# Side work in a chunked recurrence: moved between slots of its rounds, and two masking instructions joined

## The chip, the cores and the metric

One core of a Trainium2 chip runs the whole program in one launch. The metric is the time on the device in microseconds (us), the median of several runs. The names of the engines: TensorE (PE) multiplies, VectorE (DVE), ScalarE (ACT) and GpSimd (POOL) work element by element, SyncE (SP) starts most of the weight loads.

## The reference, cut to what matters

Two blocks of a language model are applied to 512 tokens of width 1024 in f32. The first block has two layers (a sliding-window attention and an RWKV-7 mixer, each followed by a convolutional FFN), the second has three attention branches, gates and a gated FFN. The change touches only the recurrence of the RWKV-7 mixer and what prepares and finishes its operands:

```
wl    = w0[dirn] + tanh(xw @ w1[dirn]) @ w2[dirn]
decay = exp(-exp(-softplus(-wl) - 0.5))
a     = sigmoid(a0[dirn] + (xa @ a1[dirn]) @ a2[dirn])
kd    = k * (1 + (a - 1) * k_a)
# for every head, 64 x 64 state, forward (dirn 0) and backward (dirn 1):
sa    = state @ (-kk)
state = state * decay + sa * (kk * a) + v * kd
y     = state @ r
# then: y_f + y_b, normalised per head, * lnx_w + lnx_b, + bonus * v, * g
```

Here kk is k * k_k, normalised per head, and bonus is the sum over a head of r * kd * r_k. There are 16 heads of 64 channels.

## The kernel before, in words

Channels are cut into KT = 8 tiles of 128 channels (two heads, called h). Tokens are cut into NC = 8 chunks of C = 64, that is TT = 4 pairs of chunks. The recurrence runs 32 rounds, i = 4 j + c, with j the channel tile and c = 0 to 3 the pair of chunks. Each round handles both heads and both directions (the backward one takes the pairs in the opposite order). A 33rd pass finishes the last pair.

A round has two halves that are interleaved on all engines. The first half (`off`) belongs to round i and needs no state. TensorE forms the score matrices NT and A of each chunk (`scores`), DVE masks them (DT and D, then M), and the inverse of a triangular matrix is built by repeated squares and products: squares S1, S2, S3 and growing factors U2 to U6, with two merges Q1 and Q2. Each square is written by TensorE into PSUM and evicted by ACT (`ev`, L1118, L1120), and each U is added up by DVE (`add_u`, L1529). The second half (`seq`) belongs to round i - 1: for each of its two chunks q, TensorE reads the state (R), DVE adds the values (X, `add_values`, L1535), TensorE solves (SA, `solve`, L866), ACT evicts SA, TensorE makes the state products and the outputs (`advance_state`, L880), DVE forms the new state (`new_state`, L1540, two instructions) and ACT evicts the outputs.

Beside this runs side work, which prepares tile j + 1 and finishes tiles j - 1 and j - 2. It is put into named slots of the rounds; a slot is a place in an engine's program right behind a step of the first half. On DVE the function `spread` (L1468) holds the table: (c, slot) tells which piece runs there. The pieces that the text speaks of are these.

- `sigmoid` (L1026, ACT) evicts the LoRA products: sw0 and sw1 are decays, sa0 and sa1 are the a of the two directions.
- `k_a` (L1225, POOL, three instructions) waits for sa0 or sa1 and makes kd and kk * a.
- `decay_sums` (the scan, L1375), `chunk_sums` (three small instructions), `centre` (L1386) and `exclusive` (L1389), all DVE, make the running sums of the decays.
- `factor` (L1041, ACT) takes exponentials of those sums: er, ea, ei for each direction, and F.
- `a_` and `r_` (L1393, L1396, DVE) multiply ea and er into the left operands AR of the next tile; `b_k` (L1234, POOL, two instructions each) multiplies ei into the right operands BK.
- `y_centre`, `y_square` (L1436), `y_var`, `y_normed`, `y_out` (L1448) are DVE's part of the normalisation of tile j - 1; `shifted_bonus` (L1063, L1067, ACT) evicts its turned bonus (zt).
- `keep_bonus` (L1402, L1404, DVE) copies the bonus sums of tile j out of PSUM at c = 2; `z_gate` (L1406, DVE) multiplies the gate of tile j - 2.

TensorE's part of the side work writes one shared PSUM bank, PP[1]. It is issued behind the reading of the state (`aux`, L715), and TensorE waits until the bank has been read (`aux_left`, L735) ahead of the next state products, since these use the same bank. At c = 2, for j >= 2, `aux_gate` (L728) waits for keep_bonus and then issues two 512-column gate products ahead of the second solve; at c = 3 `aux_left` waits for zt ahead of the first state products and for y_out's result ahead of the second.

No planner sets this order: each engine runs its own list, written out by hand, strictly in order, and the engines meet at semaphores. The `Steps` objects count, for each engine and kind of work, the named steps in the order of lists such as `PRE_ACT` (L628) and `INV_DVE` (L638), so these lists must have the order in which the program issues the steps.

Of the kernel before, what the change touches and what calls it, by code (L numbers as in the profile page):

```python
# [15 lines left out]
P = 128  # L16
T = 512
D = 1024
# [133 lines left out]
def build(nc, ctx, x_in, mem_in, w_in, vec_in, row_in, const_in, small_in, x_spill, out):  # L152
# [474 lines left out]
    PRE_PE = ["ss", "sw0", "sa0", "sw1", "sa1"]  # L627
    PRE_ACT = ["ksq", "rn", "sw0", "sa0", "sw1", "sa1", "er0", "ea0", "ei0", "er1", "ea1", "ei1", "F"]  # L628
    PRE_DVE = ["mx", "kkn", "G0", "G1", "AR0", "AR1"]
# [7 lines left out]
    INV_ACT = two("S1", "S2", "S3", "T", "Q1", "Q2")  # L637
    INV_DVE = two("DT", "D", "M", "U2", "U3", "U4", "U5", "U6")  # L638
    INV_POOL = two("U1")
# [22 lines left out]
    PI, PJ, PX, PP = psum[0:2], psum[2:4], psum[4:6], psum[6:8]  # L662
    both_x, both_p = (banks[:, 1024 * k:1024 * k + 1024].rearrange("p (h b) -> p h b", h=2) for k in (2, 3))
    hf = lambda i: slice(64 * i, 64 * i + 64)
# [323 lines left out]
    def act_rwkv(act, link, copy_tiles):  # L988
# [86 lines left out]
        for i, (name, _) in enumerate(VARIANTS):  # L1075
# [10 lines left out]
            elif name == "rw_r":  # L1086
# [20 lines left out]
                copy(name, 7)  # L1107
                for n in ("er1", "ea1", "ei1", "F"):
                    factor(0, n)
# [3 lines left out]
        for i in range(ITERS + 1):  # L1113
# [20 lines left out]
            if off:  # L1134
                if c == 0 and more:
                    ksq(j + 1)
                if i == 0:
                    act.preload_act_table_set("natural_log_exp_and_others")
                if c == 1 and more:
                    sigmoid(j + 1, "sa0", PP[1])  # L1140
                if c == 2 and more:
                    sigmoid(j + 1, "sa1", PP[1])
                if c == 3 and j:
                    shifted_bonus(j - 1, PP[1])
                for h in range(2):
                    ev("S1", h, flat(R.P2[:, h, :, :]), 256)
                if i == 0:
                    act.activation(R.h_high[0], R.w1h, ACT.Copy).then_inc(h_high, 1)
                    w2_split(1)
            if seq:  # L1150
                solved(0)
            if off:
                for h in range(2):
                    ev("S2", h, flat(R.P4[:, h, :, :]), 256)
                if c == 3 and more:
                    factor(j + 1, "er1")
                for h in range(2):
                    ev("S3", h, flat(R.D[:, h, :, :]), P)
                if c == 0 and more:
                    norm_k(j + 1)  # L1160
                if c == 3 and more:
                    factor(j + 1, "ea1")
            if seq:
                outputs(0)
            if off:
# [13 lines left out]
                if c == 3 and more:  # L1179
                    factor(j + 1, "ei1")  # L1180
                    factor(j + 1, "F")
                for h in range(2):
# [3 lines left out]
                if c == 1 and more:  # L1186
                    sigmoid(j + 1, "sw1", PP[1])
            if seq:
                solved(1)
# [124 lines left out]
    def dve_rwkv(dve, link, move_values):  # L1314
# [76 lines left out]
        def a_(j, d):  # L1391
            ra.wait(dve, j, f"ea{d}")
            dve.scalar_tensor_tensor(R.AR[j % 2][d][:, :, 0, :], c8(ea[d]), -1.0, c8(kkn), ALU.mult, ALU.mult)  # L1393

        def r_(j, d):
            rd.inc(dve.tensor_tensor(R.AR[j % 2][d][:, :, 1, :], c8(er[d]), c8(R.r[:, j, :]), ALU.mult), f"AR{d}")  # L1396

# [62 lines left out]
        dve.wait_ge(*release[tiles_of["rw_r"][0]])  # L1460
        for d in range(2):
            a_(0, d)
            r_(0, d)
        wait_tile(dve, tiles_of["rw_g1"][-1])
# [3 lines left out]
        def spread(i, slot):  # L1468
# [20 lines left out]
            elif at_ == (1, "U5") and more:  # L1489
                centre(j + 1, 0)  # L1490
            elif at_ == (1, "U6") and more:
                exclusive(j + 1, 0)
            elif at_ == (2, "M") and prev:
# [5 lines left out]
            elif at_ == (2, "U4"):  # L1499
                if more:  # L1500
                    chunk_sums(j + 1, 1)
                if prev:
                    y_var(j - 1)
            elif at_ == (2, "U5"):
                if more:
                    centre(j + 1, 1)
                if j >= 2:
                    z_gate(j - 2, PP[1])
            elif at_ == (2, "U6") and more:
                exclusive(j + 1, 1)  # L1510
            elif at_ == (3, "M") and more:
                a_(j + 1, 0)
            elif at_ == (3, "U2") and more:
                r_(j + 1, 0)
            elif at_ == (3, "U3") and prev:
                y_normed(j - 1)
            elif at_ == (3, "U4") and more:
                a_(j + 1, 1)
                r_(j + 1, 1)
            elif at_ == (3, "U5") and prev:  # L1520
                y_out(j - 1, PP[1])
            if j == KT - 1 and c and slot in ("U2", "U5"):
                z_low(2 * c - 2 if slot == "U5" else 2 * c - 3) if slot == "U5" or c > 1 else None
        for i in range(ITERS + 1):
# [26 lines left out]
            if off:  # L1551
                p2.wait(dve, i, "NT")
                for h in range(2):
                    d2.inc(dve.tensor_tensor(R.NM[:, h, :, :], PJ[h][:, 0:P].unsqueeze(1).to_broadcast([P, 3, P]), below, ALU.mult),
                           f"DT_{h}")
                p2.wait(dve, i, "A")
# [26 lines left out]
            if seq:  # L1583
                new_state(1)
            if off:
                spread(i, "U6")
        y_bonus(KT - 1)
# [1354 lines left out]
```

## Time and profile before

| | |
|---|---|
| median of 3 runs | 2828.63 us (2822.2 to 2829.63) |
| profiled execution | 2827.91 us, its span 2826.1 us |
| PE, DVE, ACT, POOL busy over the span | 2700.9, 1453.3, 1257.5, 1133.8 us |
| mean granted TensorE clock | 0.992 |
| rounds of the recurrence | from about 778 to 1245 us |
| PE busy in 778 to 1245 us | 423.79 of 467 us |

The span runs from the first to the last instruction of the profiled execution. Busy time of an engine is the time in which an instruction of it runs; a wait in front of an instruction is idle time, and the profile names what ended it. Positions are microseconds from the start of the span.

### The profile page before, as it was taken

The numbers are of one execution on the slowest core, as the hardware profiler recorded it, in microseconds if no ns is written. First come the engines' busy times: TensorE is split into PE (matmuls) and PEld (weight loads), VectorE is DVE, ScalarE is ACT, GpSimd is POOL, SyncE is SP. The second block draws the span as 40 slices with busy tenths as digits, with TensorE's granted clock in tenths as the row PEclk, the third lists the DMA queues.
The fourth block names the chain that finished last, engine by engine and source line by source line (L and its number), as shares of the span: only waits on it lengthen the run. The fifth ranks groups of instructions, "written<-read, shape, count | busy, mean of one in ns | idle before, by whom it ended". The sixth has DMA issues, their size and how long they took to land.

```text
span 2826.1 us, 54935 instructions
## 1 busy us (share of the span) xinstructions
PE 2700.9 (96%) x23332; PEld 2152.8 (76%) x23332; DVE 1453.3 (51%) x2497; ACT 1257.5 (44%) x2264; POOL 1133.8 (40%) x666
## 2 busy tenths in 40 slices
PE   7999999989989999989999999899999999999999
PEld 5678888857777777777888877577777777788887
DVE  7946885067667777754888212702223324244410
ACT  5754443234565556544444325634444454422221
POOL 4234444534543333315444445043333533544443
PEclk9999999999999999999999999999999999999999
DMA  5112332322200000012332332032221322333322
GB/s 166 50 45 90 97 91 91 95 97 86 93 24 6 8 7 8 6 46 83 97 96 88 96 93 70 12 113 76 76 76 61 107 79 83 97 91 96 95 89 78
DMA packets 63459, 208.87 MB, mean 74 GB/s; under 512 B 11248, under 2 KB 11504, under 8 KB 62832
## 3 DMA queue, kind: packets, MB, share of 16 engines
q1 hardware_dynamic: 60704, 193.10, 22.1%
q0 software_dynamic: 1936, 10.91, 1.1%
q8 instruction: 186, 3.05, 0.4%
q10 hardware_dynamic: 576, 1.35, 0.2%
q14 instruction: 57, 0.47, 0.1%
HBM read 199.95 MB, written 4.19 MB: 72 GB/s over the span
## 4 chain that ended last, share of the span: by engine, by line
PE 86%; DVE 8%; ACT 3%; issue 2%; POOL 0%; DMA 0%; SPq 0%; DVEq 0%; ACTq 0%
PE banks L1673 22%; PE banks L1675 22%; PE banks L1674 22%; PE banks L780 6%; PE banks L789 1%; PE banks L1817 1%; DVE low L540 1%; PE banks L1865 1%; PE banks L1879 1%; ACT arena L1120 1%; PE banks L1854 1%; DVE arena L1533 1%; PE banks L846 1%; PE banks L1710 1%; DVE arena L2681 1%
## 5 line engine op out<-in xcount | busy, mean ns | idle before, releaser
L312 POOL TENSOR_TENSOR low<-arena,high 128x1024 fp32r<-128x1024 f32 (+1 forms) x376 | 877.0, 2333 | 1250.1 <-ACT high L303 1246.6
L1673 PE MATMUL banks<-high,high 128*128 128x512 f32 (+1 forms) x2752 | 1093.2, 397 | 35.5 <-POOL low L312 20.1
L1675 PE MATMUL banks<-high,low 128*128 128x512 f32 (+1 forms) x2752 | 1081.3, 393 | 0.0
L1674 PE MATMUL banks<-low,high 128*128 128x512 f32 (+1 forms) x2752 | 1081.2, 393 | 0.0
L303 ACT ACTIVATE high<-arena 128x1024 fp32r<-128x1024 f32 (+1 forms) x376 | 382.0, 1016 | 797.2 <-PE banks L1675 795.8
L1673 PEld LDWEIGHTS banks<-high,high 128*128 128x128 f32 x2752 | 519.7, 189 | 166.6 <-POOL low L312 18.1
L1675 PEld LDWEIGHTS banks<-high,low 128*128 128x128 f32 x2752 | 519.7, 189 | 120.3
L1674 PEld LDWEIGHTS banks<-low,high 128*128 128x128 f32 x2752 | 520.2, 189 | 118.2 <-issue 1.9
L2579 DVE TENSOR_TENSOR arena<-banks,arena 128x512 f32<-128x512 f32 x48 | 33.1, 691 | 424.9 <-PE banks L1675 423.7
L780 PE MATMUL banks<-arena 64*64 64x64 f32 x5632 | 207.5, 222 | 36.6 <-ACT arena L1120 31.4
L2710 DVE SCALAR_TENSOR_TENSOR arena<-arena 128x511 f32<-128x511 f32 x88 | 237.2, 2695 | 3.1
L780 PEld LDWEIGHTS banks<-arena 64*64 64x64 f32 x5632 | 182.5, 135 | 69.6 <-ACT arena L1120 40.4
L2734 DVE TENSOR_TENSOR arena<-banks,arena 128x512 f32<-128x512 f32 x132 | 91.3, 691 | 225.1 <-PE banks L1675 223.5
L540 DVE TENSOR_TENSOR low<-arena,high 128x512 fp32r<-128x512 f32 (+1 forms) x142 | 185.5, 1308 | 24.4 <-ACT high L534 23.1
L1120 ACT ACTIVATE arena<-banks 128x256 f32<-128x256 f32 (+2 forms) x384 | 138.5, 383 | 107.8 <-PE banks L780 55.2
L1533 DVE TENSOR_TENSOR arena<-banks,arena 128x128 f32<-128x128 f32 x320 | 85.5, 288 | 122.3 <-PE banks L780 121.4
L1280 POOL TENSOR_TENSOR arena<-arena 128x128 f32<-128x128 f32 x64 | 28.2, 461 | 268.4 <-DVE arena L1559 268.4
L534 ACT ACTIVATE high<-arena 128x512 fp32r<-128x512 f32 (+1 forms) x142 | 86.2, 609 | 42.5 <-DVE arena L1341 27.3
L2545 DVE SCALAR_TENSOR_TENSOR arena<-banks,arena 128x512 f32<-128x512 f32 (+1 forms) x44 | 41.2, 936 | 105.8 <-ACT arena L2037 98.8
L2053 ACT ACTIVATE arena<-banks 128x512 f32<-128x512 f32 (+2 forms) x48 | 27.8, 579 | 123.7 <-PE banks L1675 94.1
L2204 ACT ACTIVATE arena<-arena 128x512 f32<-128x512 f32 x44 | 27.8, 632 | 99.1 <-DVE arena L2710 99.0
L2197 ACT ACTIVATE arena<-arena 128x512 f32<-128x512 f32 x88 | 70.3, 799 | 0.0
(293 smaller groups left out, 2982.6 us busy)
## 6 DMA issues: line engine op xcount, KB each, us to landing
arena<-weights SPq DMA_DIRECT2D x302, 512.0 KB, 3.5
arena<-weights SPq DMA_DIRECT2D x48, 448.0 KB, 3.2
arena<-weights SPq DMA_DIRECT2D x28, 256.0 KB, 2.6
arena<-tables POOLq DMA_DIRECT2D x5, 448.0 KB, 3.6
arena<-x_t SPq DMA_DIRECT2D x4, 512.0 KB, 6.2
x_spill<-arena POOLq DMA_DIRECT2D x1, 2048.0 KB, 9.3
arena<-small_weights POOLq DMA_DIRECT2D x16, 128.0 KB, 2.8
arena<-x_spill POOLq DMA_DIRECT2D x1, 2048.0 KB, 9.1
```

The lines of the kernel that those rows point to most:

```text
L303: act.activation(wsplit[w % SPLITS][0][:, 0:n], ring[w % RING][:, 0:n], ACT.Copy).then_inc(w_high, 1)
L312: pool.tensor_tensor(lo[:, 0:n], ring[w % RING][:, 0:n], hi[:, 0:n].bitcast(F32), ALU.subtract).then_inc(w_low, 1)
L534: act.activation(dst[0], src((s0 + i) % 2), ACT.Copy).then_inc(act_high, 1)
L540: dve.tensor_tensor(dst[1], src((s0 + i) % 2), dst[0].bitcast(F32), ALU.subtract).then_inc(act_low, 1)
L780: mm = pe.matmul(bank[hf(p ^ flip), col + C * q:col + C * q + C], lhs(hf(p), q), rhs(hf(p), q), start=True, stop=True)
L1120: a2.inc(act.activation(dst, PJ[h][:, 0:n], ACT.Copy), f"{name}_{h}")
L1533: d2.inc(dve.tensor_tensor(u, PI[h][:, 0:P], u, ALU.add), f"U{s}_{h}")
L1673: pe.matmul(dst, hi[:, c], x[0], start=kt == 0, stop=False)
L1674: pe.matmul(dst, hi[:, c], x[1], start=False, stop=False)
L1675: mm = pe.matmul(dst, lo[:, c], x[0], start=False, stop=kt == kts_of[t] - 1)
L2710: dve.scalar_tensor_tensor(a[:, 0:T - 1], b[:, 1:T], vcol("conv_w", L * 132 + 88 + g * FT + i), a[:, 0:T - 1], ALU.mult, ALU.add).then_inc ...
L2734: dve.tensor_tensor(F.up[:, n % 2, :], bank_of(t), F.rs, ALU.mult).then_inc(up_scaled, 1)
```

## The change

ScalarE: at c = 2 the sigmoid sa1, and at c = 3 the shifted bonus, move from ahead of the S1 evictions to behind the S2 evictions. At c = 1 the sigmoid sa0 stays ahead of the S1 evictions. At c = 3 the factors move one place each: er1 from behind S2 to behind S3, ea1 from behind S3 to behind the T evictions (after ei1), and F from there to behind the Q1 evictions.

VectorE: exclusive(0) moves from the end of c = 1 to U4 of c = 2, and exclusive(1) from the end of c = 2 to U5 of c = 2. At c = 3, r_ now comes ahead of a_ in each direction: r_(0) at M, a_(0) at U2, r_(1) at U4, a_(1) at U5 ahead of y_out. The slot behind the new state at the end of a round is empty and is gone. The two DT instructions, one for each head with 3 x 128 results a partition, become one over both heads, which reads two PSUM banks.

```diff
-    PRE_ACT = ["ksq", "rn", "sw0", "sa0", "sw1", "sa1", "er0", "ea0", "ei0", "er1", "ea1", "ei1", "F"]
+    PRE_ACT = ["ksq", "rn", "sw0", "sa0", "sw1", "sa1", "er0", "ea0", "ei0", "er1", "ei1", "ea1", "F"]
-    INV_DVE = two("DT", "D", "M", "U2", "U3", "U4", "U5", "U6")
+    INV_DVE = ["DT"] + two("D", "M", "U2", "U3", "U4", "U5", "U6")
...
# ScalarE, round i
+                if c == 1 and more:
+                    sigmoid(j + 1, "sa0", PP[1])
                 if i == 0:
                     act.preload_act_table_set("natural_log_exp_and_others")
-                if c == 1 and more:
-                    sigmoid(j + 1, "sa0", PP[1])
-                if c == 2 and more:
-                    sigmoid(j + 1, "sa1", PP[1])
-                if c == 3 and j:
-                    shifted_bonus(j - 1, PP[1])
                 for h in range(2):
                     ev("S1", h, flat(R.P2[:, h, :, :]), 256)
...
                     ev("S2", h, flat(R.P4[:, h, :, :]), 256)
-                if c == 3 and more:
-                    factor(j + 1, "er1")
+                if c == 2 and more:
+                    sigmoid(j + 1, "sa1", PP[1])
+                if c == 3 and j:
+                    shifted_bonus(j - 1, PP[1])
                 for h in range(2):
                     ev("S3", h, flat(R.D[:, h, :, :]), P)
...
                 if c == 3 and more:
-                    factor(j + 1, "ea1")
+                    factor(j + 1, "er1")
...
                 if c == 3 and more:
                     factor(j + 1, "ei1")
-                    factor(j + 1, "F")
+                    factor(j + 1, "ea1")
                 for h in range(2):
                     ev("Q1", h, flat(R.P2[:, h, :, :]), 256)
...
+                if c == 3 and more:
+                    factor(j + 1, "F")
...
# VectorE: a_ now carries the step AR, and r_ the wait for er
-            elif at_ == (1, "U6") and more:
-                exclusive(j + 1, 0)
...
             elif at_ == (2, "U4"):
                 if more:
+                    exclusive(j + 1, 0)
                     chunk_sums(j + 1, 1)
...
                     centre(j + 1, 1)
+                    exclusive(j + 1, 1)
                 if j >= 2:
                     z_gate(j - 2, PP[1])
-            elif at_ == (2, "U6") and more:
-                exclusive(j + 1, 1)
             elif at_ == (3, "M") and more:
+                r_(j + 1, 0)
+            elif at_ == (3, "U2") and more:
                 a_(j + 1, 0)
-            elif at_ == (3, "U2") and more:
-                r_(j + 1, 0)
...
             elif at_ == (3, "U4") and more:
-                a_(j + 1, 1)
                 r_(j + 1, 1)
-            elif at_ == (3, "U5") and prev:
-                y_out(j - 1, PP[1])
+            elif at_ == (3, "U5"):
+                if more:
+                    a_(j + 1, 1)
+                if prev:
+                    y_out(j - 1, PP[1])
...
                 p2.wait(dve, i, "NT")
-                for h in range(2):
-                    d2.inc(dve.tensor_tensor(R.NM[:, h, :, :], PJ[h][:, 0:P].unsqueeze(1).to_broadcast([P, 3, P]), below, ALU.mult),
-                           f"DT_{h}")
+                d2.inc(dve.tensor_tensor(R.NM, both_j[:, :, 0:P].unsqueeze(2).to_broadcast([P, 2, 3, P]),
+                                         below.unsqueeze(1).to_broadcast([P, 2, 3, P]), ALU.mult), "DT")
```

Ahead of the rounds, where tile 0 is prepared, ei1 and ea1 change places on ScalarE, and r_ and a_ on VectorE.

## Rows read from the trace of the kernel before

**Rows 1.** Busy time in stretches: c = 2 and c = 3 of tile j = 5.

```profile
1106.89:1123.67 16.78, 15.55 (x433) 12.55 (x428) 13.00 (x34) 8.80 (x23) 5.62 (x6) 1.00 0.01 3
1123.67:1137.47 13.80, 12.15 (x400) 10.76 (x396) 12.03 (x29) 9.50 (x26) 6.77 (x6) 1.00 0.02 4
```

**Rows 2.** Waits in 778:1245: engine, line, waited-for; us, times, longest.

```profile
PE banks L780 <- DVE arena L1559: 3.8, 9, 1.0
...
PE banks L872 <- DVE arena L1538: 2.4, 7, 0.6
...
PE banks L789 <- DVE arena L1533: 2.0, 9, 0.4
```

**Rows 3.** Timeline, DVE, tile 4, edge and step c = 2: start, length.

```profile
1046.40 0.68 DVE L1389 TENSOR_TENSOR arena<-arena 128x512 f32<-128x512 f32 x1
...
1051.54 1.41 DVE L1436 TENSOR_TENSOR arena<-arena 128x512 f32<-128x512 f32 x1
...
1053.70 0.53 DVE L1550 TENSOR_TENSOR arena<-arena 128x128 f32<-128x128 f32 x1
1054.15 1.21 DVE L1375 TENSOR_TENSOR_SCAN arena<-arena 128x512 f32<-128x512 f32 x1
...
1057.20 0.15 DVE L1404 COPY arena<-banks 128x8 f32<-128x8 f32 x1
```

**Rows 4.** Timeline, PE, c = 2 of tile 4: start, length, idle before.

```profile
1047.56 0.39 PE L694 MATMUL banks<-lora_low,low 64*128 64x512 f32 x1
1047.79 0.39 PE L695 MATMUL banks<-high,w_low 64*128 64x512 f32 x1
1048.27 1.15 PE L780 MATMUL banks<-arena 64*64 64x64 f32 x32
...
1051.94 0.27 PE L888 MATMUL banks<-arena 64*64 64x64 f32 x1
...
1056.03 0.69 PE L789 MATMUL banks<-arena 64*64 64x64 f32 x32 [0.18 <-DVE arena L1533]
...
1057.86 1.12 PE L705 MATMUL banks<-arena 128*128 128x512 f32 x2
```

**Rows 5.** Timeline, ACT, c = 2 of tile 4: sigmoid sa1, later evictions.

```profile
1048.23 0.69 ACT L1032 ACTIVATE arena<-banks,arena 128x512 f32<-128x512 f32 x1 [1.23 <-PE banks L695]
...
1051.10 0.74 ACT L1120 ACTIVATE arena<-banks 128x256 f32<-128x256 f32 x2 [0.32 <-PE banks L780]
```

**Rows 6.** Timeline, POOL, c = 2 of tile 4: the three k_a instructions.

```profile
1049.83 1.22 POOL L1230 TENSOR_SCALAR arena<-arena 128x512 f32<-128x512 f32 x1
1051.13 1.27 POOL L1231 TENSOR_TENSOR arena<-arena 128x512 f32<-128x512 f32 x1
1052.48 1.60 POOL L1232 TENSOR_TENSOR arena<-arena 128x512 f32<-128x512 f32 x1
```

**Rows 7.** Timeline, PE, c = 3 of tile 4: S1, state products, solve.

```profile
1065.06 1.15 PE L780 MATMUL banks<-arena 64*64 64x64 f32 x32 [0.39 <-DVE arena L1559]
...
1068.73 0.27 PE L888 MATMUL banks<-arena 64*64 64x64 f32 x1
...
1074.39 0.45 PE L872 MATMUL banks<-arena 64*64 64x64 f32 x8 [0.30 <-DVE arena L1538]
```

**Rows 8.** Timeline, ACT, c = 3 of tile 4: er1, the Q1 evictions.

```profile
1068.17 0.71 ACT L1051 ACTIVATE arena<-arena 128x512 f32<-128x512 f32 x1
...
1072.93 0.66 ACT L1120 ACTIVATE arena<-banks 128x256 f32<-128x256 f32 x2 [0.62 <-PE banks L789]
```

**Rows 9.** Timeline, DVE, c = 3 of tile 4: r_ of direction 1.

```profile
1072.29 1.76 DVE L1396 TENSOR_TENSOR arena<-arena 128x512 f32<-128x512 f32 x1
```

**Rows 10.** Timeline, DVE, edge into c = 3: both DT instructions together.

```profile
1063.80 1.01 DVE L1554 TENSOR_TENSOR arena<-banks,arena 128x384 f32<-128x384 f32 x2
```

**Rows 11.** Line L1554 over the whole run: ns shortest/median/longest, first and last start.

```profile
L1554 DVE TENSOR_TENSOR arena<-banks,arena x64: 545/548/558, 779.1 to 1243.3; 128x384 f32<-128x384 f32 x64
```

**Rows 12.** Busy time in a stretch; third last column is the granted clock.

```profile
978.00:1005.00 27.00, 24.77 (x614) 19.70 (x606) 17.77 (x48) 13.47 (x34) 5.96 (x7) 0.81 0.01 3
```

More of the change, by code:

```diff
@@ L662, in build @@
     PI, PJ, PX, PP = psum[0:2], psum[2:4], psum[4:6], psum[6:8]
-    both_x, both_p = (banks[:, 1024 * k:1024 * k + 1024].rearrange("p (h b) -> p h b", h=2) for k in (2, 3))
+    both_j, both_x, both_p = (banks[:, 1024 * k:1024 * k + 1024].rearrange("p (h b) -> p h b", h=2) for k in (1, 2, 3))
     hf = lambda i: slice(64 * i, 64 * i + 64)
@@ L1107, in act_rwkv @@
                 copy(name, 7)
-                for n in ("er1", "ea1", "ei1", "F"):
+                for n in ("er1", "ei1", "ea1", "F"):
                     factor(0, n)
@@ L1392, in a_ @@
             ra.wait(dve, j, f"ea{d}")
-            dve.scalar_tensor_tensor(R.AR[j % 2][d][:, :, 0, :], c8(ea[d]), -1.0, c8(kkn), ALU.mult, ALU.mult)
+            rd.inc(dve.scalar_tensor_tensor(R.AR[j % 2][d][:, :, 0, :], c8(ea[d]), -1.0, c8(kkn), ALU.mult, ALU.mult), f"AR{d}")
         def r_(j, d):
-            rd.inc(dve.tensor_tensor(R.AR[j % 2][d][:, :, 1, :], c8(er[d]), c8(R.r[:, j, :]), ALU.mult), f"AR{d}")
+            ra.wait(dve, j, f"er{d}")
+            dve.tensor_tensor(R.AR[j % 2][d][:, :, 1, :], c8(er[d]), c8(R.r[:, j, :]), ALU.mult)
         def rkk(j):
@@ L1461, in dve_rwkv @@
         for d in range(2):
+            r_(0, d)
             a_(0, d)
-            r_(0, d)
         wait_tile(dve, tiles_of["rw_g1"][-1])
@@ L1584, in dve_rwkv @@
                 new_state(1)
-            if off:
-                spread(i, "U6")
         y_bonus(KT - 1)
```

## The prediction, written before the change was run

> **What bounds the kernel now.** I read in this order: the busy table and the slices of the page, busy time per stretch, who waited for whom, then the timeline of each engine through one tile. TensorE is busy 96% of the span, and the page's 40 slices show that only the stretch from about 778 to 1245 us, the recurrence, looks different: matmuls of 64x64, and all engines half busy. The change acts there alone (its edits ahead of the loop only reorder work that runs beside the last projections), so at most 467 us are touched. In the two steps where most of the change falls, c = 2 takes 16.78 us with PE busy for 15.55, c = 3 takes 13.80 with 12.15 [rows 1]. So PE is also the bound inside the steps, and what can be won is its idle time. Of that, over all 32 steps, DVE is named for 3.8 us before the first squares (waiting for D), 2.4 before the solve (waiting for X) and 2.0 before the merge (waiting for U4) [rows 2]. That is 8.2 us, 0.29% of the kernel, and it is the reader's first bound: whatever is lifted off DVE's edges can hardly give more. The rest of PE's idle time is waits for evictions that stay as they are.
>
> All positions below are those of the tile j = 4, whose steps c = 2 and c = 3 start near 1047 and 1064 us; tiles 1 to 6 repeat them to 0.02 us except where the clock was down. The sum is made against the profiled execution, 2827.9 us (span 2826.1 and 1.8 around it); the median of the runs is 2828.6.
>
> **Edge into c = 2: exclusive(0) leaves.** The sum takes 0.68 us, but its successor starts 0.60 later [rows 3], so 0.60 leaves the chain new_state, sum, DT, D. PE starts S1 at 1048.27; its last LoRA product started at 1047.79, 0.23 behind the one before it, and gives way after as long, so at 1048.02 PE is the bound again [rows 4]. Worth 0.25, not 0.60.
>
> **Sigmoid sa1 behind the S2 evictions.** PE must see sa1 before its state products (aux_left). Until now they start at 1051.94 without a stall [rows 4]. The first of the two evictions at 1051.10 is S2_1, about 0.38 of their 0.74 long, ready 0.25 earlier than there; the sigmoid then runs 1051.2 to 1051.9 (0.69 us) [rows 5] and PE goes on at about 1051.95. The 0.25 of the edge is eaten. From here PE runs without a gap to the merge at 1056.03, where it waited 0.18 for DVE [rows 4]: that 0.18 is the only further gain in reach, and it needs DVE to be earlier.
>
> **What else hangs on sa1.** POOL's three k_a instructions start at 1049.83 now [rows 6] and must wait for the sigmoid: they start at about 1051.95, 2.1 us later. POOL and DVE get in each other's way: y_square takes 1.41 us in the middle of them, against 0.68 for the same shape alone [rows 3], and POOL's last product takes 1.60 against 1.27 [rows 6]. Each started only when the other's instruction was over: y_square began at 1051.54, POOL's product ended at 1052.40, and 0.6 later y_square was done; new_state's second instruction took 0.53 against 0.29 until POOL's last ended at 1054.08 [rows 3, 6]. So I treat it as turns. (The Trainium skill, "SBUF — State Buffer", section "SBUF: two separate sides", says so of DVE instructions with two SBUF inputs against GpSimd: the one that starts first holds the shared port pair for its whole length. The trace agrees with the 1.41. By an even split of bandwidth instead, each turn would cost half of the other instruction and the price below would be about halved.)
>
> Played through with turns: y_square 1051.3 to 1052.0 alone; add_u3 to 1052.45; new_state's first (it reads PSUM) to 1052.7; its second slips in between POOL's first and second, to 1052.95; POOL 1052.95 to 1054.15; scan, 1.13 of its 1.21 [rows 3] net, to 1055.3; POOL to 1056.5; add_u4 to 1055.8 (PSUM, not held). The merge starts at 1055.93, a gain of 0.1. Then, **new in this place, exclusive(0)**: it is issued at 1055.75, waits for POOL until 1056.45, ends at 1057.05. Behind it in DVE's queue stand the three chunk sums (0.6), y_var (0.6), X of the second half (0.2) and keep_bonus (0.15): the bonus is copied at 1058.6 instead of 1057.35 [rows 3]. For j >= 2 PE waits for it ahead of the gate product, which starts at 1057.86 today [rows 4]. So the gate starts at about 1058.65, **+0.8 us in each of five tiles (j = 2 to 6), +4.0**. At j = 1 there is no gate, but the solve behind it waits for X: +0.9. At j = 0 there is no y work and DVE has over 1 us to spare: 0. exclusive(1), in the same step after centre(1), ends near 1060.3, ahead of z_gate, which waits for the gate product anyway, and ahead of add_u6: hidden. Bounds: below, DVE is never held, X and the bonus are ready ahead of PE, and c = 2 gives -0.17 each; above, new_state's second instruction loses its turn to POOL's second (1.27) and the scan to the third: add_u4 ends at 1057.0 and the whole step is 1.0 to 1.35 later. Between them the order of requests decides, and the value taken is the row-by-row play above.
>
> **Edge into c = 3: exclusive(1) leaves.** PE waited 0.39 for D ahead of S1 [rows 7]; 0.60 earlier makes that zero: -0.39 in tiles 1 to 6. At j = 0 PE has no transposes there and the whole 0.60 counts. The bonus shift moved off the front of the S1 evictions matters in so far as it would otherwise become the next bound; in its new place behind S2 it holds PE's state products (aux_left waits for zt). er1, the same length, 0.71, stands there now at 1068.17, and PE's products start at 1068.73 [rows 7, 8]: they would start at 1068.95. Cost +0.23, also at j = 7 (+0.2), where nothing is won at the edge.
>
> **c = 3, U4: a_(1) leaves, r_(1) stays.** Today both stand ahead of X; r_ runs 1.76 beside POOL's product, and PE waits 0.30 at the solve [rows 7, 9]. With r_ first, at 1071.7, it is done before POOL begins (POOL waits for ei1, whose slot is kept). PE's solve follows its previous product after 0.66, at 1074.03 instead of 1074.39: -0.36, and -0.6 at j = 0. At U5, a_(1) waits for POOL's second product and ends near 1075.3; y_out (as long as one 512-wide instruction) then ends 0.04 behind the moment at which PE wants it: +0.04. ea1 ahead of the Q1 eviction is 0.41 longer than F was; the eviction had 0.62 us of idle time ahead of it in that place [rows 8], so nothing. F behind it meets an idle ACT. r_(0) and a_(0) change places beside POOL, same lengths: 0.
>
> **DT in one instruction.** Two of 128x384 take 1.01 together and one takes 0.548 [rows 10, 11], so the second adds 0.464, of which 0.40 is 384 elements at the rate of the 512-element instructions. One of 768 saves 0.06. It counts only where S1 waits for D: after the two edges above are cleared, that is three edges of the last tile, -0.2. (The Trainium skill, "Vector Engine (DVE) Microarchitecture Reference", section "Measured stream behaviour on trn2", gives about 75 ns per instruction, which would be -0.2 as well, and -2.4 if every step showed it.) Bounds: 0 and 32 x 0.06 = 1.9.
>
> **Sum.** c = 2: +4.0 + 0.9 = +4.9. c = 3: 6 x (-0.39 + 0.23 - 0.36 + 0.04) = -2.9, j = 0: -1.2, j = 7: +0.2, together -3.9. DT: -0.2. Net +0.8 on 2827.9: **2828.7, forecast 2829**, no change. This measurement can tell about 0.3%, 8.5 us, from nothing.
>
> **The rivals.**
> 1. DVE is not held by POOL at the new places (the k_a instructions fall into its gaps). c = 2 gives 7 x -0.17 = -1.2; with -3.9 and -0.2: 2822.6. For it: y_square becomes 0.7 shorter for certain, and DVE was only 0.18 late at the merge. Against: the scan and exclusive(0) have two inputs in SBUF and fall beside POOL's 3.3 us of work.
> 2. The other side: POOL takes the turns ahead of new_state and of the scan, so that late sa1 makes c = 2 slower at its merge. 6 x 1.35 = +8.1, less 3.9 and 0.2: +4.0, 2832. It decides where POOL's second instruction is issued before new_state's second one, which is a matter of less than 0.1 us in my play.
> 3. All stalls that name DVE go and neither sa1 nor zt is late: -8.2, 2819.7. Against it speak the 1051.94 and 1068.73 of PE, each earlier than the end of the activation put in front.
> 4. The clock. Of the recurrence, 978 to 1005 us ran at a mean granted clock of 0.81 [rows 12], and c = 2 of that tile took 3 us longer than its like. One such stretch (half of 2.4 GHz) more or less is +-3 us, and shifted idle times could move it; it adds to any of the others. Alone it reaches 0.3% only with three.
>
> **How the numbers follow.** Forecast 0.50 (own range 2825 to 2832), rival 1 0.22, rival 2 0.15, rival 3 0.06, rival 4 as what decides 0.07. The bounds of the c = 2 term and one clock stretch give 2821 to 2834. Faster by over 0.3% (below 2820.1) needs most of rival 3 or rival 1 with a clock stretch fewer: 0.07. Slower by over 0.3% (above 2837.1) needs rival 2 with a stretch more: 0.07. The rest, 0.86, is no measurable change.
>
> **What would show it.** Right: S1 starts at once behind PE's LoRA products (c = 2) and transposes (c = 3); y_square at 0.68; the k_a instructions about 2 us later in their step; scan or exclusive(0) stretched to 1.2 or more; a PE wait for DVE (keep_bonus) before the gate product; short PE waits for ACT (sigmoid, shifted bonus) before the state products; no wait for X at the solve of c = 3; c = 2 longer, c = 3 shorter, both by under 1 us. Wrong: exclusive(0) at 0.68 and the gate at once (rival 1), a long second instruction of new_state and a long wait at the merge (rival 2), or a change of length in c = 0 or c = 1 or outside the recurrence, for which I name no cause.

## The result and the profile after

The changed kernel takes 2836.82 us (median of 15 runs, 2829.38 to 2844.06) against 2828.63 (15 runs, 2822.2 to 2834.8): ratio 1.0025, 95% interval 1.0016 to 1.0034. By this ratio, which compares the two kernels as they ran side by side, it is slower by some 7 us; the medians lie 8.2 us apart. The forecast was 2829 with 2821 to 2834, so the time lies above the range. In short, the steps of the recurrence are as long as before when TensorE's clock is up, and the loss is time that TensorE spends at half clock, of which a new wait makes more. The profiled execution took 2838.1 us, with a span of 2836.3 and a mean granted clock of 0.988, where the kernel before had 0.992.

**Steps at full clock.** Busy time in stretches of the changed kernel, each from the start of one DT instruction to the next (c = 1, 2 and 3 of tile 2; the columns are those of [rows 1], with the granted clock third from the end):

```profile
911.62:926.26 14.64, 13.64 (x426) 11.79 (x430) 10.40 (x30) 7.25 (x22) 4.37 (x5) 1.00 0.02 4
926.26:943.66 17.40, 15.68 (x429) 12.65 (x423) 14.08 (x34) 8.47 (x24) 5.78 (x6) 1.00 0.01 3
943.66:957.38 13.72, 12.71 (x422) 11.33 (x416) 11.40 (x28) 10.12 (x27) 7.05 (x7) 1.00 0.06 14
```

Before, the same steps took 15.24, 16.80 and 13.80 us [rows 1 for the last two]. So c = 1 is 0.60 shorter (exclusive(0) is gone from it), c = 2 is 0.60 longer and c = 3 is 0.08 shorter. One tile at full clock is 0.08 shorter than before, which is nothing.

**Inside c = 2.** The timeline of DVE in that step, the counterpart of [rows 3]: y_square, new_state, the scan, exclusive(0), keep_bonus.

```profile
931.25 0.68 DVE L1437 TENSOR_TENSOR arena<-arena 128x512 f32<-128x512 f32 x1
...
932.68 0.29 DVE L1551 TENSOR_TENSOR arena<-arena 128x128 f32<-128x128 f32 x1
932.89 2.30 DVE L1375 TENSOR_TENSOR_SCAN arena<-arena 128x512 f32<-128x512 f32 x1
...
935.63 1.17 DVE L1389 TENSOR_TENSOR arena<-arena 128x512 f32<-128x512 f32 x1
...
938.12 0.16 DVE L1405 COPY arena<-banks 128x8 f32<-128x8 f32 x1
```

POOL in the same step (k_a, the counterpart of [rows 6]):

```profile
931.87 0.77 POOL L1230 TENSOR_SCALAR arena<-arena 128x512 f32<-128x512 f32 x1 [2.82 <-ACT arena L1032]
932.72 1.38 POOL L1231 TENSOR_TENSOR arena<-arena 128x512 f32<-128x512 f32 x1
934.18 2.07 POOL L1232 TENSOR_TENSOR arena<-arena 128x512 f32<-128x512 f32 x1
```

And PE, in c = 2 and c = 3 (the counterpart of [rows 4, 7]; in square brackets the idle time ahead of a row and who ended it):

```profile
927.66 0.39 PE L695 MATMUL banks<-high,w_low 64*128 64x512 f32 x1
927.98 1.15 PE L780 MATMUL banks<-arena 64*64 64x64 f32 x32
...
931.82 0.46 PE L888 MATMUL banks<-arena 64*64 64x64 f32 x16
...
935.86 0.69 PE L789 MATMUL banks<-arena 64*64 64x64 f32 x32 [0.17 <-DVE arena L1534]
...
938.33 1.12 PE L705 MATMUL banks<-arena 128*128 128x512 f32 x2 [0.57 <-DVE arena L1405]
...
944.49 0.66 PE L712 MATMUL banks<-arena 128*128 128x128 f32 x4
945.07 1.15 PE L780 MATMUL banks<-arena 64*64 64x64 f32 x32
...
948.92 0.46 PE L888 MATMUL banks<-arena 64*64 64x64 f32 x16
```

The reader is to see three things. POOL now waits 2.82 us for the sigmoid, and its last two instructions lie beside the scan, which takes 2.30 where it took 1.21, and beside exclusive(0), 1.17 for 0.68, while y_square is back at 0.68 from 1.41. The bonus is copied late, so PE waits 0.57 ahead of the gate product, a wait that was not there before. And PE's old waits at the edge into c = 3 (0.39) and at the solve of c = 3 (0.30) are gone [rows 7].

**Waits of PE in the recurrence**, 777 to 1253 us, the counterpart of [rows 2] (line of the waiting instruction, who it waited for; us, times, longest):

```profile
PE banks L780 <- ACT arena L1120: 30.5, 62, 1.0
PE banks L705 <- DVE arena L1405: 2.9, 5, 0.6
PE banks L789 <- DVE arena L1534: 2.3, 11, 0.4
...
PE banks L780 <- DVE arena L1559: 1.1, 4, 0.3
...
PE banks L872 <- DVE arena L1539: 0.6, 1, 0.6
```

Waits for DVE were 3.8 + 2.4 + 2.0 us before and are 2.9 + 2.3 + 1.1 + 0.6 now: 1.3 us fewer, not 7 more.

**Where the 10 us of the profile are.** In the tiles where the clock was down. The recurrence has some 44 us at half clock in this profile and had some 14 in the one before: 10 in tile 0, 7 in c = 2 of tile 1, and the rest in c = 2 of tiles 4, 5 and 6. Stretches around the last three (one ahead, then one with the clock near half; busy times of PE, PEld, DVE, ACT and POOL, and the granted clock third from the end):

```profile
1048.00:1058.00 10.00, 8.94 (x260) 8.04 (x257) 8.65 (x20) 6.08 (x15) 5.10 (x5) 1.00 0.02 3
1058.00:1065.00 7.00, 6.34 (x74) 3.36 (x78) 2.52 (x8) 1.42 (x5) 0.00 (x0) 0.54 0.00 0
1109.00:1119.00 10.00, 9.73 (x275) 8.49 (x265) 8.73 (x18) 5.69 (x15) 5.78 (x6) 1.00 0.02 4
1119.00:1129.00 10.00, 8.55 (x126) 5.22 (x130) 4.79 (x16) 2.14 (x8) 0.00 (x0) 0.55 0.01 3
1174.00:1184.00 10.00, 9.36 (x262) 8.23 (x260) 8.22 (x19) 6.08 (x15) 4.77 (x5) 1.00 0.01 3
1184.00:1194.00 10.00, 8.93 (x138) 5.63 (x138) 5.00 (x13) 2.70 (x9) 0.00 (x0) 0.55 0.01 2
```

The clock has two levels, 2.4 and 1.2 GHz. Where it falls is seen in stretches of half a microsecond, here of tile 5, and in PE's timeline of the same place:

```profile
1119.50:1120.00 0.50, 0.50 (x16) 0.46 (x15) 0.47 (x2) 0.09 (x1) 0.00 (x0) 1.00 0.12 33
1120.00:1120.50 0.50, 0.09 (x4) 0.00 (x0) 0.50 (x3) 0.00 (x0) 0.00 (x0) 0.55 0.00 0
...
1184.50:1185.00 0.50, 0.32 (x1) 0.32 (x2) 0.50 (x5) 0.00 (x0) 0.00 (x0) 0.91 0.00 0
```

```profile
1118.20 0.69 PE L789 MATMUL banks<-arena 64*64 64x64 f32 x32 [0.16 <-DVE arena L1534]
1119.37 0.72 PE L780 MATMUL banks<-arena 64*64 64x64 f32 x16 [0.48 <-ACT arena L1120]
1120.68 2.08 PE L705 MATMUL banks<-arena 128*128 128x512 f32 x2 [0.58 <-DVE arena L1405]
...
1184.68 1.89 PE L705 MATMUL banks<-arena 128*128 128x512 f32 x2 [0.57 <-DVE arena L1405]
```

A mean of 0.55 over half a microsecond is 0.05 us at full clock and the rest at half. So in tile 5 it falls at 1120.05, at the end of the products that started at 1119.37 and took 0.72, that is when the wait for the bonus has not lasted at all. In tile 6 it falls at 1184.9, 0.2 behind the start of the gate product, which takes 1.9 to 2.1 us instead of 1.12. What PE did ahead of the gate is the same in both: a pause of 0.16 or 0.17 at the merge, one of 0.48 for the Q1 eviction, and then the new one. In tile 1, which has no gate product, the third pause is the wait for X at the solve, and there the clock falls inside it:

```profile
877.50:878.00 0.50, 0.03 (x2) 0.00 (x0) 0.50 (x4) 0.00 (x0) 0.00 (x0) 0.71 0.00 0
...
878.13 0.69 PE L872 MATMUL banks<-arena 64*64 64x64 f32 x8 [0.60 <-DVE arena L1539]
```

Tiles 4, 5 and 6 have c = 2 of 20.11, 20.74 and 20.70 us instead of 17.40. Before, one c = 2 (j = 3) had such a stretch, being 19.76 long [rows 12]. A stretch of 10 us costs 4.0 us (tile 5: 3.34 in c = 2 and 0.69 in c = 3), so in this stretch one microsecond at half clock costs about 0.4.

### The profile page after: what moved, and what is told of

Same layout as the page of the kernel before. It is cut to its first block, busy times and chain, and to the rows that moved or that the text cites. A ratio compares the mean times of both kernels' runs of the same rounds, so it can differ in the third digit from the quotient of the medians.

```text
span 2836.3 us, 54901 instructions
## 1 busy us (share of the span) xinstructions
PE 2711.5 (96%) x23332; PEld 2162.0 (76%) x23332; DVE 1452.9 (51%) x2465; ACT 1254.4 (44%) x2264; POOL 1132.0 (40%) x666
## 4 chain that ended last, share of the span: by engine, by line
PE 88%; DVE 7%; ACT 3%; issue 1%; POOL 0%; DMA 0%; DVEq 0%; SPq 0%; ACTq 0%
PE banks L1671 22%; PE banks L1672 22%; PE banks L1673 22%; PE banks L780 6%; PE banks L789 1%; PE banks L1815 1%; DVE low L540 1%; PE banks L773 1%; ACT arena L1120 1%; PE banks L1877 1%; PE banks L1863 1%; PE banks L1852 1%; PE banks L1708 1%; DVE arena L2679 1%; PE banks L846 1%
```

## The experiments

Every run lists its mean granted clock; 2 x (1 - clock) x time is its time at half clock, and that is given below as the mean over the runs of a kernel, next to the ratio to the kernel before, run beside it on the same chip. e1 to e4 ran on one chip, e5 to e12 on another; the chip of the first measurement is not on record. A least-squares fit over all runs of all kernels, one level for each kernel and one common slope, gives 0.32 us for each microsecond at half clock, so that the level is an estimate of the kernel's time at full clock. The clock is listed to three decimals, and one step in the last of them is 6 us at half clock, so the slope is an estimate too, and if anything low.

| kernel | ratio [95% interval] | half clock, us | full-clock level, us | c = 1, 2, 3 |
|---|---|---|---|---|
| before (three sets, 72 runs) | 1 | 39 to 44 | 2814.4 to 2815.0 | 15.24, 16.80, 13.80 |
| changed (15 runs) | 1.0025 [1.0016, 1.0034] | 63 | 2815.6 | 14.64, 17.40, 13.72 |
| e9, changed again | 1.0017 [1.0008, 1.0026] | 57 | 2814.3 | 14.64, 17.40, 13.72 |
| e1, sum behind the bonus | 0.9999 [0.9985, 1.0013] | 49 | 2810.8 | 14.64, 16.80, 13.72 |
| e2, sigmoid back | 0.9964 [0.9952, 0.9976] | 29 | 2806.9 | 14.64, 16.41, 13.72 |
| e3, changed, PE filled | 0.9997 [0.9989, 1.0006] | 40 | 2813.7 | 14.64, 17.48, 13.72 |
| e4, before, bonus late | 1.0061 [1.0048, 1.0074] | 69 | 2819.7 | 15.24, 17.79, 13.80 |
| e10, e4 with PE filled | 1.0006 [0.9997, 1.0014] | 30 | 2820.4 | 15.24, 17.78, 13.80 |
| e5, before, sigmoid late | 1.0007 [0.9998, 1.0016] | 46 | 2816.3 | 15.25, 16.95, 13.80 |
| e6, before, PE filled | 1.0010 [1.0002, 1.0019] | 39 | 2819.8 | 15.25, 17.52, 13.80 |
| e7, e1 and e2 together | 0.9963 [0.9951, 0.9976] | 38 | 2807.0 | 14.65, 16.41, 13.72 |
| e8, e7 with PE filled | 0.9973 [0.9961, 0.9984] | 35 | 2810.3 | 14.65, 17.14, 13.72 |
| e11, e7 with the bonus shift back | 0.9962 [0.9949, 0.9976] | 37 | 2807.5 | 14.65, 16.41, 13.95 |
| e12, before, the two sums moved | 0.9976 [0.9966, 0.9985] | 36 | 2810.5 | 14.64, 16.41, 14.30 |

(The steps are those of tiles at full clock, DT to DT. The standard error of a half-clock mean is 1 to 2 us for the kernel before and 2 to 6 us for the others. The level of the kernel before is given for the sets that list its clocks.)

**e1.** exclusive(0) out of the bonus's way.

```diff
             elif at_ == (2, "U4"):
-                    exclusive(j + 1, 0)
             elif at_ == (2, "U5"):
+                    exclusive(j + 1, 0)
                     centre(j + 1, 1)
```

> The changed kernel with one edit: exclusive(0) moves from U4 of c = 2 (ahead of keep_bonus) to U5 of c = 2 (behind add_u5), so that the bonus is copied about 1.2 us earlier. Steps (DT to DT, full clock) in the changed kernel: c = 1 14.64, c = 2 17.40, c = 3 13.71. Theory 1 (PE's 0.57 wait ahead of the gate product costs 0.57 in five tiles and, more, it brings TensorE's clock down to half in c = 2): c = 2 at 16.8, no wait for L1405, fewer half-clock stretches in c = 2, time 7 to 12 us below the changed kernel, that is 2825 to 2829 and 2 to 4 us under the kernel before. Theory 2 (only the wait itself counts, the stretches are chance): 3 us below the changed kernel, about 2833, and the granted clock stays near 0.988. Theory 3 (the loss comes from another part, the scan held by POOL or the waits for ACT): under 2 us below the changed kernel.

Measured: 2825.99 (before beside it 2826.94). c = 2 is 16.80, as expected, so the late bonus was worth 0.60 in a tile, and the ratio is 0.26% below the changed kernel's. But the time is not 2 to 4 us under the kernel before, as theory 1 had it. Half-clock time fell only to 49 us with a wide spread (2816 to 2838 us), and in the profile three tiles still had the clock down in c = 2, at the same place and with no wait at the gate. Tile 4:

```profile
1052.00:1052.50 0.50, 0.50 (x11) 0.39 (x8) 0.50 (x4) 0.00 (x0) 0.00 (x0) 0.69 0.00 0
...
1050.39 0.69 PE L789 MATMUL banks<-arena 64*64 64x64 f32 x32 [0.16 <-DVE arena L1534]
1051.56 0.72 PE L780 MATMUL banks<-arena 64*64 64x64 f32 x16 [0.48 <-ACT arena L1120]
1052.26 2.07 PE L705 MATMUL banks<-arena 128*128 128x512 f32 x2
```

So the gate wait is not needed for a fall; the pauses at the merge and for the Q1 eviction can be enough.

**e2.** The sigmoid sa1 ahead of the S1 evictions again (two lines moved back).

> The changed kernel with one edit: at c = 2 the sigmoid sa1 is back ahead of the S1 evictions, so POOL's three instructions start 2 us earlier again. Theory 1: scan back to 1.21, exclusive(0) to 0.68, y_square up to 1.41, the wait for keep_bonus down from 0.57 to 0.1 to 0.3, c = 2 near 17.0, fewer half-clock stretches, 5 to 10 us below the changed kernel (2827 to 2832). Theory 2: 2 us below it. Theory 3 (exclusive(0) at U4 alone is to blame, whatever POOL does): the wait stays at 0.5 and the time at the changed kernel's.

Measured: 2815.64, 11 us below the expected 2827 to 2832, and 0.36% faster than the kernel before. The expectation had c = 2 near 17.0 with a short wait left at the gate. c = 2 is 16.41, a whole microsecond shorter than in the changed kernel. DVE in c = 2 of tile 4 (y_square, scan, exclusive(0), keep_bonus):

```profile
1043.20 0.89 DVE L1437 TENSOR_TENSOR arena<-arena 128x512 f32<-128x512 f32 x1
...
1045.29 1.21 DVE L1375 TENSOR_TENSOR_SCAN arena<-arena 128x512 f32<-128x512 f32 x1
...
1046.94 0.68 DVE L1389 TENSOR_TENSOR arena<-arena 128x512 f32<-128x512 f32 x1
...
1048.93 0.15 DVE L1405 COPY arena<-banks 128x8 f32<-128x8 f32 x1
```

With POOL's work over before the scan, scan and sum are at their own length, and the sum at U4 makes nobody wait: neither the merge nor the gate product has a wait for DVE in it. In this profile no c = 2 has the clock down. The rival that blamed exclusive(0) at U4 whatever POOL does is out. The cost of the late sigmoid itself is seen here as well: from S1 to the state products PE needs 3.68 us in c = 2, where the changed kernel needs 3.84.

**e3.** PE kept at work in its wait by 16 products, which are thrown away.

```diff
             if i % TT == 2 and j >= 2:
+                for _ in range(4):
+                    product(PP[0], 256, half_of(R.NM, 0, 1), half_of(R.NM, 0, 1))
                 bd.wait(pe, j, "bon")
```

> The changed kernel with one addition: for j >= 2, ahead of PE's wait for keep_bonus, 16 extra products of 64x64 into an unused part of a PSUM bank (about 0.46 us), which fill the wait of 0.57. Nothing else moves. Theory 1: the steps keep their length at full clock (c = 2 17.40), but the half-clock stretches in c = 2 become as rare as before (1 in 7 tiles or fewer), the mean granted clock rises to 0.991 or more, and the time falls by 4 to 8 us to 2828 to 2832. Theory 2 and 3: no change, 2836, clock 0.988.

Measured: 2827.22, half-clock time 40 us. The steps nearly keep their length (17.48 for 17.40), the other engines have the same work, and the excess is gone. PE's timeline there (each f32 product leaves two records, so the extra ones are 32 of the 48; no wait is left ahead of L705):

```profile
1113.43 1.45 PE L782 MATMUL banks<-arena 64*64 64x64 f32 x48 [0.48 <-ACT arena L1122]
1114.82 1.12 PE L705 MATMUL banks<-arena 128*128 128x512 f32 x2
```

The stretches of the recurrence in that profile:

```profile
788.00:880.00 92.00, 84.07 (x2530) 73.59 (x2534) 65.23 (x169) 51.03 (x135) 31.57 (x33) 0.95 0.04 11
880.00:1205.00 325.00, 300.53 (x9032) 255.17 (x9026) 238.34 (x610) 190.42 (x498) 107.45 (x118) 1.00 0.04 14
```

From 880 to 1205 us, that is tiles 2 to 6 with the filled waits, the clock is never down. It still is in tiles 0 and 1, which have no gate product and no filling; in tile 1 it falls inside a wait of 0.60 for X.

**e4.** The disputed wait put into the kernel before, without the change.

```diff
                 if prev:
+                    if j >= 2:
+                        for _ in range(2):
+                            link(dve.tensor_reduce(R.v8, y8(j - 1, 1), AX.X, ALU.add))
                     y_var(j - 1)
```

> The kernel before with one addition: for j >= 2, two further copies of the y_var reduction (0.6 us each in a row) ahead of keep_bonus. The bonus comes 1.2 us later, at 1058.55 instead of 1057.35 in tile 4, so PE waits 0.7 ahead of the gate product in five tiles (six with the last). Directly 6 x 0.7 = +4. Theory 1: +8 to +12 with more half-clock stretches in c = 2 and a clock of 0.988. Theory 2: +4 with the clock of the kernel before. Theory 3 (something else in the change brings the clock down): +4 as well.

Measured: 2842.0, +0.61%, half-clock time 69 us; more than the 8 to 12 us expected. c = 2 grows by 0.99 in five tiles, about 5 us directly, and the full-clock level says +5. The rest, 10 of the 15 us between the medians or 12 of the 17 by the ratio, goes with the clock. The wait in the list of PE's waits:

```profile
PE banks L705 <- DVE arena L1404: 4.1, 5, 0.9
```

**e10.** e4 and, ahead of the wait, five of the product lines of e3.

> The kernel before with the bonus 1.2 us late (two further reductions ahead of keep_bonus, as in the earlier run, which was 15 us slower with 69 us at half clock and a PE wait of 0.93 ahead of the gate product), and now with 20 extra 64x64 products on PE ahead of that wait, 0.9 us by the 0.73 that 16 of them took. Direct cost as without them, +4 to +5. Theory 1 (idle PE in that place brings the clock down): half-clock time back to 40 to 45 us, time +5 over the kernel before. Theory 1c (the wait has to do with it only by its length, filled or not): half-clock time stays near 69, +15.

Measured: 2830.42, +0.06%, half-clock time 30 us. c = 2 has the same 17.78, and the full-clock level is the same; only 39 us at half clock are gone, and 0.55% or 15 us by the ratios with them. (The time is below the direct +5, since this kernel has 11 us less at half clock than the kernel before too.) The whole recurrence in one stretch:

```profile
780.00:1242.00 462.00, 419.77 (x12772) 358.11 (x12772) 335.93 (x889) 267.83 (x697) 149.58 (x162) 1.00 0.05 15
```

**e9.** The changed kernel unaltered, on the chip of e10.

> The changed kernel once more, unaltered, so that its time, its half-clock time and those of the kernel before come from one chip and stand beside the next run. Theory 1 (the excess is half-clock time provoked by PE's wait ahead of the gate product): 6 to 8 us above the kernel before, with about 20 us more at half clock. Theory 2 (chance of the first measurement): 0 to 3 us above it and the same half-clock time.

Measured: 2831.11 against 2827.86, ratio 1.0017, half-clock time 57 us against 41. The excess is there again, 4.8 us by the ratio against 7.1 at first, which the two intervals do not tell apart, and the full-clock level is that of the kernel before within 1 us. In the profile the stretch that answers to the one above has a mean clock of 0.97:

```profile
776.00:1245.00 469.00, 428.24 (x12588) 361.02 (x12592) 330.74 (x852) 267.57 (x699) 151.04 (x165) 0.97 0.05 15
```

**e5.** The sigmoid alone, late in the kernel before.

> The kernel before with one part of the change alone: at c = 2 the sigmoid sa1 moves from ahead of the S1 evictions to behind the S2 evictions. Measured so far: at full clock the changed kernel equals the kernel before, and each microsecond at half clock costs about 0.36. Theory 1a (the late sigmoid brings POOL's three instructions beside the scan and takes the clock down): scan near 2.3, PE's wait at the merge stays at 0.17 or grows to 0.3, c = 2 at 16.9 to 17.1 for 16.8 and so +1 to +2 directly, and 10 us or more of further half-clock time, +3 to +5 through the clock; in all 2831 to 2834. Theory 1b (only the wait ahead of the gate product takes the clock down, which is absent here since no exclusive sum stands ahead of the bonus): +1 to +2, 2828 to 2829, half-clock time as before (39 us). Theory 2 (the clock is chance): as 1b.

Measured: 2832.1 against 2828.56, ratio 1.0007 with 1 in the interval. c = 2 grows by 0.15, half-clock time is 46 against 44. That is theory 1b: without a sum ahead of the bonus nothing waits at the gate, and half-clock time stays as it was, within 3 us. The scan is held here as well:

```profile
988.11 2.29 DVE L1375 TENSOR_TENSOR_SCAN arena<-arena 128x512 f32<-128x512 f32 x1
```

**e6.** The extra products of e3 in the kernel before.

> The kernel before with 16 extra 64x64 products on PE ahead of the gate product for j >= 2 (0.46 us each time, here with no wait to fill, since the bonus is ready). Directly 6 x 0.46 = +2.8 at full clock. Theory 1 (PE's sparse stretch around the merge of c = 2 takes the clock down): half-clock time falls from 39 us by about 10 us, so -3.6 through the clock, in all -1 to 0, near 2826. Theory 2: +2.8, 2830.

Measured: 2832.39, ratio 1.0010; a miss. The 16 products took 0.73 us, not 0.46 (c = 2 is 17.52), which makes +4.4 directly, and half-clock time moved by -5 us with an error of 3 to 4. In its profile the clock fell in c = 2 of tiles 1, 3 and 5, in tiles 3 and 5 among these very products. So added work on PE where it does not wait costs more than any gain in clock here.

**e7.** e1's and e2's edits together.

> The changed kernel with both edits that helped: sigmoid sa1 ahead of the S1 evictions, and exclusive(0) at U5 behind add_u5. With the sigmoid back alone c = 2 was 16.41 with no PE wait for DVE in it; the bonus was just in time. Theory 1: the bonus comes 0.6 earlier, but nothing waits for it, so c = 2 stays at 16.41 and the time at 2815 to 2817, half-clock time near 29 us. If a wait too short to be listed is left ahead of the gate, c = 2 falls to 16.3 and the time by 0.7.

Measured: 2819.42 against 2828.56, ratio 0.9963 [0.9951, 0.9976]. c = 2 is 16.41 as in e2, so the bonus was already in time there. The time and the half-clock time (38 us) are above what was expected, but the ratios of e2 and e7 are alike, and both kernels are faster than the kernel before and the changed one.

**e8.** e7 with the extra products.

> The kernel of the run beside it (both edits) with the 16 extra PE products ahead of the gate product for j >= 2. Directly +2.8 (6 x 0.46) at full clock. Theory 1: the half-clock time in c = 2 was already zero in the profile with the sigmoid back, so nothing is left to win there and the time rises by 2 to 3 us. If it falls, short stretches in c = 2 are still common in the runs without a profile.

Measured: 2821.47, 2 us above e7, and the level 3 us above. As expected: nothing left to fill.

**e11.** e7 with the shifted bonus ahead of the S1 evictions of c = 3.

> The changed kernel with the sigmoid sa1 ahead of the S1 evictions of c = 2 and exclusive(0) at U5 (this was 9.5 us under the kernel before), and in addition the shifted bonus back ahead of the S1 evictions of c = 3. c = 3 was 13.72. By the terms of the prediction the move was needed because the shift would hold the first S1 eviction, and it cost a wait of 0.23 ahead of the state products: with it back, PE's S2 starts about 0.3 late and the state products 0.23 early, so c = 3 stays within 13.6 to 13.8. If the wait for zt was no cost in fact, c = 3 is 0.2 to 0.3 longer, and the time 2 us longer.

Measured: c = 3 is 13.95 for 13.72, time 2817.29 against e7's 2819.42, alike within the spread. The terms of the prediction had c = 3 within 13.6 to 13.8, so they miss this. With the shift ahead of the S1 evictions PE needs 4.03 us from S1 to the state products, behind the S2 evictions 3.85, before 3.67. Moving the bonus shift gains 0.23 in a tile at full clock, too little for the times.

**e12.** The kernel before with the two exclusive sums moved, nothing else.

> The kernel before with one part of the change alone: exclusive(0) to U4 and exclusive(1) to U5 of c = 2; the sigmoids, the order at c = 3 and DT as before. If the gain of the kernel with the sigmoid back (-10 us, c = 1 14.64, c = 2 16.41, c = 3 13.72) comes from these two sums: c = 1 14.7, c = 2 16.4 to 16.5, c = 3 13.8, time -7 to -9. Rival: the sums alone give 3 us (the two edges, 7 x 0.25 + 7 x 0.39 less the late bonus) and the rest came from c = 3 and DT.

Measured: 2822.14, ratio 0.9976. c = 2 is 16.41, so that the sums alone give all that c = 1 and c = 2 give, but c = 3 is 14.30: with the first squares earlier, the bonus shift, still ahead of the S1 evictions, and the wait for X hold it. From 14.30 to 13.95 (e11) is 0.35, mostly the order of r_ and a_: e12 has PE's waits of 0.30 for X at the solve (2.4 us in all, as before) and e11 has none. The two kernels also differ in DT and in the order of the factors, which were not tried alone. From 13.95 to 13.72 is the bonus shift.

**The falls counted.** One profile for each kernel, c = 2 of tiles 1 to 6. With all three pauses (merge, Q1 eviction, gate or solve) the clock fell in 4 of 6 (changed), 3 of 6 (e9) and, in tiles 2 to 6, 2 of 5 (e4). With the first two only it fell in 1 of 6 (before), 3 of 6 (e1) and 1 of 6 (e5), and in 3 of 6 of e6, two of them among its extra products. With the third filled it fell in none of tiles 2 to 6 (e3, e10). In e2, e7, e8, e11 and e12 PE has no pause at the merge of c = 2 either, and it fell in none of 30. These are small numbers, but they point to the merge and the Q1 eviction as the thin spot, which the new wait makes worse.

## Why the prediction was wrong

- **Edges.** Right in kind. PE starts S1 of c = 2 0.32 behind its last LoRA product instead of 0.48, a gain of 0.16 (0.25 was forecast), and S1 of c = 3 0.58 behind its transposes, with no wait where there was one of 0.39.
- **Sigmoid sa1 and zt.** Right. From S1 to the state products PE needs 3.84 and 3.85 us (c = 2 and 3), where it needed 3.67 in both: 0.17 and 0.18, forecast 0.25 and 0.23. No wait is listed there; e2, with the sigmoid back, has 3.68 in c = 2, so it is the sigmoid.
- **Turns between POOL and DVE.** Right in kind and nearly in size: y_square 0.68, the scan 2.30, exclusive(0) 1.17, a PE wait of 0.57 for the bonus. The play gave a gate product 0.8 later in each of five tiles. Counted from the DT of c = 1 it starts at 26.71 us instead of 26.10, so 0.6 later. e1 measures the bonus at 0.60 and e2 both effects (bonus, and scan with the pause at the merge) at 0.99. At j = 1 the wait for X at the solve came as forecast, 0.60 for 0.9. (The Trainium skill, "SBUF — State Buffer", section "SBUF: two separate sides", has whichever of the two engines starts first hold the shared port pair for its whole instruction. The trace agrees: the scan starts in POOL's second instruction, ends 1.09 us behind that one's end, against 1.21 for a scan alone, and meanwhile POOL's third takes 2.07 instead of 1.27.)
- **X at the solve of c = 3.** Right: forecast -0.36, the wait of 0.30 is gone, and e12 against e11 gives 0.35, with DT and the factors' order in it. The wait for y_out did not show.
- **DT.** Right: one instruction takes 0.95 for 1.01. It was not measured by itself.
- **Sum at full clock.** Forecast +0.8 us; the fit says -0.7 between e9 and the kernel before on its chip, and about +1 for the first set. For each of tiles 2 to 6 the terms gave +0.8 - 0.48 = +0.32 and the steps give -0.08, mostly since the gate is 0.6 late and not 0.8 and c = 3 gains more. The terms held in kind and within 0.4 us a tile. (A reading in the prediction is too wide: tiles 1 to 6 do not all repeat. c = 2 is 14.68 in tile 1, which has no gate product, and 16.55 in tile 6, against 16.80. The sum does not use it.) Rival 2 (POOL ahead of new_state) did not happen: new_state's second instruction took 0.29.
- **The step that failed** is rival 4, the clock. The text took a half-clock stretch as chance, "+-3 us", "it adds to any of the others", with 0.07 as what decides. Over many runs it is in good part a consequence of the very term that the text had worked out, the wait of PE for the late bonus, and that term was priced with nothing for the clock. Half-clock time rose by 16 us on one chip (e9, 41 to 57) and to 63 us in the first measurement; at 0.3 to 0.4 us each that is 5 to 8 us, the size of the whole excess. e3 and e10 show it by the reverse: the same wait filled with products that nobody uses, the same step lengths, and 17 to 23 us (changed kernel, 57 or 63 to 40) and 39 us (e4, 69 to 30) fewer at half clock. Each run is compared by its ratio to the kernel before on its own chip: e10 lies far from e4, and e3 lies clear of the first measurement and just clear of e9. The wait was priced at 4.0 us (0.8 in five tiles); it costs 3 directly, which the shorter edges give back, and 5 to 8 in clock.
- **Why there.** Ahead of it PE already waits at the merge (0.17) and for the Q1 eviction (0.48), so the late bonus added a third pause to a thin spot. That the three act together is argued from the rows and from the counts above, not shown; in tile 5 the clock fell before the third had lasted at all, so that fall is not its work. What is shown is that filling the third brings half-clock time back in e3 and e10, as a mean over the runs.
- **Open.** e1 has no gate wait and 49 us at half clock, against 39 for the kernel before with the same 16.80; with an error of nearly 5 that may be chance. It differs in c = 2 by the late sigmoid with POOL beside the scan, and by the place of the step in time. Which it is, if any, was not tried. Nor was the pause at the merge filled by itself, which the counts would single out.

## What to carry to other kernels

Before side work is moved, list what stands behind it in its engine's queue, and who waits for that: moving the sigmoid cost PE 0.17 us where it was read, but one microsecond a tile by way of DVE, since it set when POOL's work would lie beside a scan and a sum. A new wait of TensorE in a place where it already pauses must be priced with the clock. Here it cost about three to four times its length, 8 to 11 us for five waits of 0.6; look in the trace at which steps the clock fell before. Try the parts one at a time: the two sums alone were worth 0.24%, with the rest of the change less the sigmoid's move it was 0.36% (the intervals of these two overlap), and that one move turned it into a loss of 0.17 to 0.25%.

## What was not expected of the hardware

- TensorE's clock fell to half in c = 2 of the changed kernel with no pause of TensorE longer than 0.6 us near it: 0.17 us at the merge, 0.48 for an eviction and 0.57 at the gate. In e1 it fell there behind the first two alone. With small products that are thrown away in the last of the pauses, time at half clock went from 57 or 63 us to 40 (e3) and from 69 to 30 (e10).
- A scan with two inputs in SBUF (1.21 us alone) took 2.30 beside a POOL product, in the changed kernel and in e5. In the recurrence of the kernel before, it never lay beside one, so rows there could not say whether it is held.
- 16 products of 64x64 in f32 take 0.73 us, 46 ns each (e6: c = 2 is 17.52 for 16.80).
